# Memory keys and values projected as fill units of the sparse stage, and a new order of weights and norms in the late stage

## The chip, the cores and the metric

The kernel runs on the 8 cores of one Trainium2 chip, as one program with eight sets of inputs. Cores 0 to 3 work on the first batch element, cores 4 to 7 on the second; each core owns 8 of the 32 blocks of 128 tokens (every fourth), and computes keys for all 4096 tokens of its batch element by itself. The metric is the device time in microseconds (us) of the slowest core.

## The reference

One decoder layer. `h = rms_norm(x)`; `h @ w_in` is cut into the columns of three branches and three merge gates; each branch has a SiLU gate:

```
A: u, v, z = gelu(a_u), layer_norm(gelu(a_v)), silu(a_z);  y = u * (tril(W) @ v + b) * z      (8 groups, chunks of 128)
B: score = sum_h w_h * relu(iq_h . ik); keep the 256 best keys of each query (causal);
   softmax attention over them (8 heads of 128, 2 kv heads), times silu(b_z)
M: kvm = rms_norm(mem) @ w_mem_kv;  k = rms_norm(kvm[keys]), v = kvm[values]                   (256 tokens, 4 heads of 256)
   softmax(rms_norm(m_q) . k) @ v, times silu(m_z)
out = x + (sig(g_a)*(A @ w_a) + sig(g_b)*(B @ w_b) + sig(g_m)*(M @ w_m)) @ w_out
```

The model width is 2048, a core has 1024 tokens of its own, and `w_mem_kv` is 2048 x 2048: 1024 columns of keys and 1024 of values.

## The kernel before

There are three stages with a barrier of all engines between them (`stage_end`). The first computes the normalized, transposed activations `hT`, the keys and values of all tokens, the queries (which go to DRAM), and the normalized, transposed memory tokens `memT`.

**The sparse stage** is written out as one list of ticks (`dsa_order`, line 937) that each engine walks through, taking its own part of each tick. For each of the 8 query blocks i there is an index block (`idx_ticks`, line 896) of 8(i+1) steps (two products of 64 rows, a relu of 128 x 1024 on ScalarE, a weighted sum every second step), a bisection for the threshold on VectorE (`dve_bis`, 20 rounds over all scores, line 1131), mask transposes on TensorE (`pe_mask`, line 1162), and attention (`att_ticks`, line 917). The order is idx 0, idx 1, then idx i+2 followed by att i. The masks of block i stand in the first steps of idx i+2; for i = 6 and 7 they stand among fill units.

**Fill units** are projections that have nothing to do with the block at hand and are strewn between its steps, 16 matmuls each, accumulated in bank 5 or 7 (`pe_fill`, line 985). `FILL` (line 880) says how many each index block takes; the last entry is the number around the last two attention blocks: 2 with the masks of block 6, all but the last 2 of the rest after attention 6, and 2 with the masks of block 7. In index blocks 2 and up fill units begin after the eighth step. There are 80: units 0 to 15 the gate of B, 16 to 31 `a_u`, 32 to 47 `a_z`, 48 to 79 the merge gate of B, which goes to DRAM (`g_d`). Their weights come in loads of 256 columns, 1 MB as bf16, cast from float32 on the way, in two buffers `wf` (`pool_fill_w`, line 976). A load serves two units in the gate of B and four elsewhere. GpSimd (POOL) issues load q+2 when TensorE has done the last unit of load q. ScalarE evicts a unit (`act_fill`, line 999), with a wait for the earlier user of its `zr` buffer.

**The late stage** uses four buffers of 2 MB (`wbuf_late`) whose loads POOL issues in its program order; `weights` (line 1301) gives for each its slot, and the event that must have passed. It begins with the memory branch (`pe_mem`, line 1513): key projections of heads 0 and 1, value projection of half the columns, query projections 0 to 3 of half the heads (a unit is two projections of 128 rows x 512 tokens), then keys, values and queries of the other half. Each unit of keys or queries is normalized along the partitions: ScalarE squares both projections (line 1405), TensorE adds them with a matrix of ones (`pe_mnorm`, line 1395), ScalarE takes the logarithm and the exponential (lines 1414, 1416), and VectorE multiplies the projections out of PSUM (line 1424), which frees their banks. `NORMS` (line 1379) is the order in which ScalarE and VectorE do this. `pe_proj` (line 354) and the sums take the 8 PSUM banks in turn, and TensorE waits until the earlier tenant of a bank has been read. Then come logits (`pe_ml`, line 1460), exponentials, value products (`pe_mo`) and SiLU gates, then the gMLP, the merge of the three branches in 96 units and the output projection. `sp_gmlp` loads the gMLP's constants on the SP queue at the start of the late stage.

Of the kernel before, what the change touches and what calls it, by code (L numbers as in the profile page):

```python
# [14 lines left out]
NB = 8  # L15
# [91 lines left out]
class Prog:  # L107
    def __init__(self, nc, table, where, counted):
# [24 lines left out]
        self.GOUT = [self.counter(f"gate{i}_out", 16) for i in range(2)]  # L133
        self.GIN = [self.counter(f"gate{i}_in", 16) for i in range(4)]
# [8 lines left out]
    def declare(self):  # L143
# [25 lines left out]
        self.q_d = self.nc.dram_tensor("q_rows", [NB, 128, 1024], BF16, kind="Internal").ap()  # L169
        self.g_d = self.nc.dram_tensor("gate_rows", [32, 128, 512], BF16, kind="Internal").ap()  # L170
        self.y = self.nc.dram_tensor("y", [NOWN, D], F32, kind="ExternalOutput").ap()

    def plan(self):
# [119 lines left out]
        m.top = n_top  # L293
# [586 lines left out]
    FILL = (2, 4, 5, 6, 8, 9, 11, 12, 23)  # L880
    GATE0 = 48
    NFILL = 80
# [78 lines left out]

    def fill_where(self, u):

        if u < 16:
            return 0, u % 8, slice(u // 8 * 512, (u // 8 + 1) * 512)
        n = u % 16 if u < self.GATE0 else u - self.GATE0
        return min(u // 16, 3), n // 2, slice((n % 2) * 512, (n % 2 + 1) * 512)

    def fill_load(self, u):
        return u // 2 if u < 16 else 8 + (u - 16) // 4  # L970

    def fill_last(self, q):

        return 2 * q + 1 if q < 8 else 16 + 4 * (q - 8) + 3

    def pool_fill_w(self, e, q):
        if q >= 2:
            e.wait_ge(*self.PE.at("fill", self.fill_last(q - 2)))
        else:
            e.wait_ge(*self.DVE.at("k", "xs", 31))  # L980
        col0 = O_BZ + q % 4 * 256 if q < 8 else (O_AU, O_AZ)[q // 4 - 2] + q % 4 * 256 if q < 16 else O_GB + (q - 16) * 256
        src = self.w_in.rearrange("(c p) n -> p c n", p=128)[:, :, col0:col0 + 256]
        e.dma_start(out=self.wf[q % 2], in_=src).then_inc(self.WF[q % 2].mark(q), 16)  # L983

    def pe_fill(self, e, u, k):
        kind, c, hs = self.fill_where(u)
# [7 lines left out]
        wc = c % 2 * 128  # L994
        i = e.matmul(self.bank(self.banks.of(("fill", u))), lhsT=self.wf[self.fill_load(u) % 2][:, k, wc:wc + 128], rhs=self.hT[:, k, hs], start=(k == 0), stop=(k == 15))  # L995
        if k == 15:
            i.then_inc(self.PE.mark("fill", u), 1)

    def act_fill(self, e, u):
        kind, c, hs = self.fill_where(u)  # L1000
        e.wait_ge(*self.PE.at("fill", u))
        if kind == 2 and u >= 34:
            e.wait_ge(*self.POOL.at("gated", u - 2))
        if kind == 3:
            e.wait_ge(*(self.GOUT[u % 2].at(u - 2) if u - 2 >= self.GATE0 else self.POOL.at("gated", u - 2)))
        out = self.BT[:, c, hs] if kind == 0 else self.AT[:, c, hs] if kind == 1 else self.zr[u % 2]
        e.activation(out=out, in_=self.bank(self.banks.of(("fill", u))), func=(AF.Silu, AF.Gelu, AF.Silu, AF.Sigmoid)[kind]).then_inc(self.ACT.mark("filled", u), 1)

    def pool_fill(self, e, u):
        kind, c, hs = self.fill_where(u)  # L1010
        if kind == 2:
            e.wait_ge(*self.ACT.at("filled", u))
            e.tensor_tensor(out=self.AT[:, c, hs], in0=self.AT[:, c, hs], in1=self.zr[u % 2], op=ALU.mult).then_inc(self.POOL.mark("gated", u), 1)

# [11 lines left out]
    def sp_dsa(self, e):  # L1026
# [3 lines left out]
        for kind, i, n in self.dsa_order():  # L1030
# [251 lines left out]
    def pool_dsa(self, e):  # L1282
        for kind, i, n in self.dsa_order():
# [17 lines left out]
    def weights(self):  # L1301
        w = {}
        w["km", 0] = (0, self.w_mkv, 0, ("fill", self.NFILL - 1))
        w["vm", 0] = (1, self.w_mkv, 1024, ("masked", 7))
        w["mq", 0] = (2, self.w_in, O_MQ, ("sum", 7, 63))
        w["km", 1] = (0, self.w_mkv, 512, ("km", "raw", 1, 1))
        w["vm", 1] = (1, self.w_mkv, 1536, ("vm", 0, 1))
        w["mq", 1] = (0, self.w_in, O_MQ + 512, ("km", "raw", 3, 1))
        w["mz", 0] = (1, self.w_in, O_MZ, ("vm", 1, 1))
        w["mz", 1] = (2, self.w_in, O_MZ + 512, ("mq", "raw", 3, 1))  # L1310
        w["av", 0] = (0, self.w_in, O_AV, ("mq", "raw", 7, 1))
        w["av", 1] = (1, self.w_in, O_AV + 512, ("M", "z", 7))
        for q in range(12):
            if q % 3:
                slot = q % 3 - 1
                free = ("A", "v", 7, slot) if q < 3 else ("y", 8 * (q - 3) + 7)
                w["g", q] = (slot, self.w_in, (O_GM, O_GA)[slot] + q // 3 * 512, free)
        for q in range(4):
            w["out", q] = ((3, 0, 1, 3)[q], self.w_out, q * 512, (None, ("y", 87), ("y", 95), ("out", 7))[q])
# [59 lines left out]
    NORMS = [("km", 0), ("km", 1)] + [("mq", u) for u in range(4)] + [("km", 2), ("km", 3)] + [("mq", u) for u in range(4, 8)]  # L1379

    def norm_back(self, site, u):
        n = self.NORMS.index((site, u))
        return self.NORMS[n - 2] if n >= 2 else None

# [33 lines left out]
    def dve_mnorm(self, e, site, u):  # L1418
        n = self.norm_width(site)
        e.wait_ge(*self.ACT.at(site, "rstd", u))  # L1420
        for dc in range(2):
            dst = self.kmT[:, 2 * u + dc, :] if site == "km" else self.mqT[:, 2 * (u // 2) + dc, self.half_of(u)]
            gain = self.col(C_GMK0 + dc) if site == "km" else self.gms[:, dc:dc + 1]
            e.scalar_tensor_tensor(out=dst, in0=self.bank(self.banks.of((site, "raw", u, dc)))[:, 0:n], scalar=gain, in1=self.msd[u % 2][:, 0:n], op0=ALU.mult, op1=ALU.mult).then_inc(self.DVE.mark(site, "n", u, dc), 1)
# [3 lines left out]

    def pe_km(self, e, h):
        if h % 2 == 0:  # L1430
            self.pe_weight(e, "km", h // 2)
        w = self.w_buf("km", h // 2)
        for dc in range(2):
            wc = (h % 2 * 2 + dc) * 128
            self.pe_proj(e, ("km", "raw", h, dc), (self.DVE, "km", "n", h, dc), lambda k: w[:, k, wc:wc + 128], lambda k: self.memT[:, k, :], n=256)

    def pe_vm(self, e, ch):
        self.pe_weight(e, "vm", ch)
        for mt in range(2):
            self.pe_proj(e, ("vm", ch, mt), (self.ACT, "vm", ch, mt), lambda k: self.memT[:, k, mt * 128:(mt + 1) * 128], lambda k: self.w_buf("vm", ch)[:, k, :])  # L1440
# [22 lines left out]
    def pe_mo(self, e, u):  # L1463
# [4 lines left out]
        e.wait_ge(*self.ACT.at("vm", 1, 1))  # L1468
# [520 lines left out]
```

## Time and profile before

| what | us |
|---|---|
| median of three runs | 1939.21 (1938.71 to 2005.43) |
| the profiled execution | 1938.85 |
| its span, slowest core (5) | 1937.3 |
| spans of the other cores | 1910.7 to 1936.7 |
| TensorE busy | 1726.7 (89%) |
| VectorE busy | 923.2 (48%) |
| ScalarE busy | 902.2 (47%) |
| GpSimd busy | 386.4 (20%) |

The span runs from the first to the last instruction of a core. Times in the rows below are counted from its start, on core 5. The busy time of TensorE is modelled for matmuls that overlap, so a row of n matmuls is best read by the start of the next row. PEclk is the clock that TensorE was granted as a share of 2.4 GHz.

### The profile page before, as it was taken

To read this page: it belongs to the slowest core of one execution; us is meant where nothing else is said; L and a number is where in the kernel's file an instruction comes from. 1 tells how busy PE (TensorE), PEld (TensorE's weight loads), DVE (VectorE), ACT (ScalarE), POOL (GpSimd) and SP (SyncE) were. 2 spreads that over 40 slices of the span, in tenths; PEclk is the share of its full clock that TensorE was granted. 3 is DMA by queue.
4 is the path that set the end of the run, shared out by engine and by line. 5 is a ranking of instruction groups with operands and counts; after the bars stand their busy time and mean duration, and the time that the engine had idled before them with its cause. 6 is when DMAs were issued, how large, how long until landed. Compare 5 with 4: busy or idle time off the path is not lost.

```text
span 1937.3 us, 31084 instructions; the slowest of 8 cores (1910.7 to 1937.3 us)
## 1 busy us (share of the span) xinstructions
PE 1726.7 (89%) x10144; PEld 838.2 (43%) x10144; DVE 923.2 (48%) x1426; ACT 902.2 (47%) x1522; POOL 386.4 (20%) x522
## 2 busy tenths in 40 slices
PE   3999999687888989989999978799759999999999
PEld 2777554222323343433554544344324444444444
DVE  3888443387594949679399301022741212121111
ACT  3888336567767787877771542283401010101000
POOL 0344644001101012110000010012523232322100
PEclk8999999788898999989999988899979999999999
DMA  9658872353412303112207646824086545455582
GB/s 198 220 194 217 142 113 64 53 71 55 55 23 33 44 13 44 23 31 42 34 4 124 102 82 99 130 45 76 1 131 98 104 70 105 71 103 126 90 214 77
DMA packets 169737, 170.53 MB, mean 88 GB/s; under 512 B 23920, under 2 KB 155248, under 8 KB 164976
## 3 DMA queue, kind: packets, MB, share of 16 engines
q0 software_dynamic: 122160, 94.87, 34.5%
q1 hardware_dynamic: 42528, 64.21, 10.8%
q10 hardware_dynamic: 4896, 9.46, 1.4%
q8 instruction: 90, 1.47, 0.3%
q14 instruction: 63, 0.52, 0.1%
HBM read 246.60 MB, written 16.78 MB: 136 GB/s over the span
## 4 chain that ended last, share of the span: by engine, by line
PE 70%; DVE 11%; issue 6%; DMA 6%; ACT 5%; POOL 1%; DVEq 0%; ACTq 0%; POOLq 0%; SPq 0%
PE ps L359 41%; PE ps L995 10%; DVE junkb L1131 6%; PE ps L1053 5%; PE ps L1171 3%; PE ps L1187 3%; PE ps L1173 3%; PE ps L1070 2%; ACT relu L1085 2%; DMA wl<-w_in 2%; DMA wkv<-w_in 2%; DMA wbr<-w_m 1%; DVE xs L592 1%; PE ps L446 1%; ACT P L1205 1%
## 5 line engine op out<-in xcount | busy, mean ns | idle before, releaser
L1131 DVE TENSOR_SCALAR_CACHE_REDUCE junkb<-S,bis 128x512 uint8<-128x512 f32 (+7 forms) x160 | 416.9, 2606 | 0.2 <-issue 0.2
L359 PE MATMUL ps<-hT,wl 128*128 128x512 bf16 x1536 | 352.2, 385 | 37.4 <-DMA wl<-w_in 22.2
L995 PE MATMUL ps<-hT,wf 128*128 128x512 bf16 x1280 | 327.5, 389 | 1.4 <-ACT rsum L1220 1.2
L1085 ACT ACTIVATE relu<-ps 128x1024 bf16<-128x1024 f32 x288 | 287.9, 1026 | 64.9 <-PE ps L1070 34.1
L359 PEld LDWEIGHTS ps<-hT,wl 128*128 128x128 bf16 x1536 | 151.9, 99 | 224.9 <-issue 48.9
L1757 ACT ACTIVATE sg<-ps 128x512 f32<-128x512 f32 x64 | 38.2, 597 | 329.0 <-PE ps L359 328.9
L1053 PE MATMUL ps<-ikT,iqb 64*128 64x512 bf16 x576 | 134.2, 463 | 64.0 <-ACT relu L1085 45.5
L1785 DVE TENSOR_TENSOR sg<-ps,sg 128x512 f32<-128x512 f32 x64 | 44.3, 692 | 300.7 <-PE ps L359 282.2
L995 PEld LDWEIGHTS ps<-hT,wf 128*128 128x128 bf16 x1280 | 107.1, 99 | 156.5 <-issue 65.7
L1205 ACT ACTIVATE P<-ps 128x512 bf16<-128x512 f32 x288 | 160.7, 604 | 11.5 <-PE ps L1187 2.1
L1171 PE MATMUL ps<-qb,kT 128*128 128x512 bf16 x288 | 109.7, 381 | 20.6 <-ACT P L1205 20.6
L1053 PEld LDWEIGHTS ps<-ikT,iqb 64*128 64x128 bf16 x576 | 44.0, 140 | 179.9 <-issue 179.6
L359 PE MATMUL ps<-wq,hT 128*128 128x512 bf16 x512 | 115.4, 379 | 0.0
L1187 PEld LDWEIGHTS ps<-Vt,P 128*128 128x128 bf16 x1152 | 87.1, 98 | 64.7 <-issue 6.8
L1187 PE MATMUL ps<-Vt,P 128*128 128x129 bf16 x1152 | 110.0, 221 | 3.7 <-ACT P L1205 3.2
L359 PE MATMUL ps<-wl,mergedT 128*128 128x512 bf16 x512 | 110.7, 379 | 2.6 <-POOL mergedT L1714 2.6
L1173 PE MATMUL ps<-negmT,ident 128*128 128x512 bf16 x288 | 109.8, 381 | 0.0
L359 PE MATMUL ps<-wkv,hTt 128*128 128x320 bf16 (+1 forms) x768 | 99.0, 287 | 0.8 <-DVE ikc L626 0.7
L983 POOL DMA_DIRECT2D wf<-w_in x24 | 28.2, 1177 | 336.3 <-PE ps L1053 172.8
L592 DVE SCALAR_TENSOR_TENSOR xs<-x,xsm,gain 128x2048 bf16<-128x2048 f32 x34 | 81.8, 2405 | 4.1 <-DVE xsm L586 0.9
L359 PEld LDWEIGHTS ps<-wkv,hTt 128*128 128x128 bf16 x768 | 74.1, 98 | 21.2 <-issue 1.8
L359 PEld LDWEIGHTS ps<-wl,mergedT 128*128 128x128 bf16 x512 | 50.0, 98 | 63.2 <-issue 3.0
(199 smaller groups left out, 2083.8 us busy)
## 6 DMA issues: line engine op xcount, KB each, us to landing
x<-xall SPq DMA_DIRECT2D x32, 1024.0 KB, 5.1
wl<-w_in POOLq DMA_DIRECT2D x14, 2048.0 KB, 20.0
wf<-w_in POOLq DMA_DIRECT2D x24, 1024.0 KB, 10.1
wq<-w_in POOLq DMA_DIRECT2D x4, 2048.0 KB, 24.6
wl<-w_mkv POOLq DMA_DIRECT2D x4, 2048.0 KB, 29.8
wl<-w_out POOLq DMA_DIRECT2D x4, 2048.0 KB, 20.7
xo<-xown SPq DMA_DIRECT2D x32, 256.0 KB, 6.6
y<-ot ACTq DMA_DIRECT2D x32, 256.0 KB, 3.3
```

What stands on the lines that cost most here:

```text
L359: i = e.matmul(self.bank(b)[:, 0:n], lhsT=lhs(k), rhs=rhs(k), start=(k == 0), stop=(k == kc - 1))
L592: e.scalar_tensor_tensor(out=self.xs_of(t), in0=self.x[t % 4], scalar=sm[:, 2:3], in1=self.gain, op0=ALU.mult, op1=ALU.mult).then_inc(self ...
L995: i = e.matmul(self.bank(self.banks.of(("fill", u))), lhsT=self.wf[self.fill_load(u) % 2][:, k, wc:wc + 128], rhs=self.hT[:, k, hs], start ...
L1053: m = e.matmul(self.bank(b0 + sub), lhsT=iq, rhs=self.ikT[half, c * 512:(c + 1) * 512], start=True, stop=True)
L1070: m = e.matmul(b[32 * j:32 * j + 32, :], lhsT=self.wsel[:, 4 * i + j, p // 2, :], rhs=self.relu_of(i, n - 1 + j % 2)[:, j // 2, :], start= ...
L1085: e.activation(out=self.relu_of(i, n), in_=self.psum[:, b0:b0 + 2, :], func=AF.Relu).then_inc(self.ACT.mark("relu", i, n), 1)
L1131: e.tensor_scalar(out=self.junkb[:, 0:nk], in0=Sv, scalar1=mid, scalar2=0.5 - TOPK, op0=ALU.is_ge, op1=ALU.add, accum_out=cnt).then_inc(DV ...
L1171: e.matmul(lg4, lhsT=self.kT[:, kvh, kt * 128:(kt + 1) * 128], rhs=self.qb[i % 2][:, 4 * kvh:4 * kvh + 4, :], start=True, stop=False)
L1173: e.matmul(lg4, lhsT=self.ident, rhs=self.negmT[:, kt, :].unsqueeze(1).to_broadcast([128, 4, 128]), start=False, stop=True).then_inc(self. ...
L1187: m = e.matmul(self.bank(4 + 2 * kvh + h // 2)[:, h % 2 * 129:h % 2 * 129 + 129], lhsT=self.Pb[n % 4][:, h * 128:(h + 1) * 128], rhs=self. ...
L1205: e.activation(out=self.Pb[n % 4], in_=self.bank(self.banks.of(("logit", i, n))), func=AF.Exp).then_inc(self.ACT.mark("P", i, n), 1)
L1785: e.tensor_tensor(out=dst, in0=self.bank(self.banks.of(("y", n))), in1=gate, op=ALU.mult).then_inc(self.DVE.mark("gy", n), 1)
```

## The change

Sixteen fill units are new. Units 16 to 23 are the keys of the memory (128 columns of `w_mkv` against the 256 memory tokens: 16 matmuls of 128 x 256), units 24 to 31 its values (128 memory tokens against 256 columns: 16 matmuls of 128 x 256). Their loads come from `w_mkv`, two units to a load. ScalarE copies them to `zr`, and SP stores them to DRAM (`km_d` in float32, `vm_d` in bf16). The later fill units move up by 16, and `FILL` changes from (2, 4, 5, 6, 8, 9, 11, 12, 23) to (2, 4, 6, 10, 14, 10, 12, 13, 25).

In the late stage the projections of keys and values are gone. SP reads `km_d` into a new tile `kmraw` and `vm_d` into `vm` at the start of the stage, ahead of the gMLP's constants. The key norms read `kmraw` instead of PSUM, and stand elsewhere in the order. POOL issues the two halves of the query weights at the first mask of block 7, where the first halves of the key and value weights stood, and in the late stage only the gate weights and `av`; slots are dealt anew.

```diff
-    FILL = (2, 4, 5, 6, 8, 9, 11, 12, 23)
-    GATE0 = 48
-    NFILL = 80
+    FILL = (2, 4, 6, 10, 14, 10, 12, 13, 25)
+    KM0, VM0, AU0, AZ0, GATE0 = 16, 24, 32, 48, 64
+    NFILL = 96
...
     def fill_load(self, u):
-        return u // 2 if u < 16 else 8 + (u - 16) // 4
+        return u // 2 if u < self.AU0 else 16 + (u - self.AU0) // 4
...
+        if kind == "km":
+            i = e.matmul(b[:, 0:256], lhsT=w[:, k, u % 2 * 128:u % 2 * 128 + 128], rhs=self.memT[:, k, :], start=(k == 0), stop=(k == 15))
+        elif kind == "vm":
+            i = e.matmul(b[:, 0:256], lhsT=self.memT[:, k, u % 2 * 128:u % 2 * 128 + 128], rhs=w[:, k, :], start=(k == 0), stop=(k == 15))
...
+            if kind == "km":
+                e.activation(out=z.bitcast(F32), in_=b[:, 0:256], func=AF.Copy).then_inc(self.ACT.mark("filled", u), 1)
+            elif kind == "vm":
+                e.activation(out=z[:, 0:256], in_=b[:, 0:256], func=AF.Copy).then_inc(self.ACT.mark("filled", u), 1)
...
+            if kind == "km":
+                e.dma_start(out=self.km_d[u - self.KM0], in_=z.bitcast(F32)).then_inc(self.GOUT[u % 2].mark(u), 16)
+            elif kind == "vm":
+                c = (u - self.VM0) // 2 * 256
+                e.dma_start(out=self.vm_d[u % 2][:, c:c + 256], in_=z[:, 0:256]).then_inc(self.GOUT[u % 2].mark(u), 16)
...
-                self.pool_weight(e, "km", 0)
-                self.pool_weight(e, "vm", 0)
+                self.pool_weight(e, "mq", 0)
+                self.pool_weight(e, "mq", 1)
...
+        w["mq", 0] = (1, self.w_in, O_MQ, ("masked", 7))
+        w["mq", 1] = (0, self.w_in, O_MQ + 512, ("fill", self.NFILL - 1))
+        w["mz", 0] = (2, self.w_in, O_MZ, ("sum", 7, 63))
+        w["mz", 1] = (1, self.w_in, O_MZ + 512, ("mq", "raw", 3, 1))
         w["av", 0] = (0, self.w_in, O_AV, ("mq", "raw", 7, 1))
+        w["av", 1] = (2, self.w_in, O_AV + 512, ("M", "z", 7))
...
-    NORMS = [("km", 0), ("km", 1)] + [("mq", u) for u in range(4)] + [("km", 2), ("km", 3)] + [("mq", u) for u in range(4, 8)]
+    NORMS = [("mq", 0), ("mq", 1), ("km", 0), ("km", 1), ("mq", 2), ("mq", 3), ("km", 2), ("km", 3)] + [("mq", u) for u in range(4, 8)]
...
     def pe_mem(self, e):
+        self.pe_mq(e, 0)
         self.pe_otr(e, NB - 1, 1)
+        self.pe_mq(e, 1)
+        self.pe_mnorm(e, "mq", 0)
+        self.pe_mq(e, 2)
+        self.pe_mnorm(e, "mq", 1)
         self.pe_mnorm(e, "km", 0)
+        self.pe_mq(e, 3)
         self.pe_mnorm(e, "km", 1)
+        self.pe_mnorm(e, "mq", 2)
+        self.pe_mq(e, 4)
         self.pe_mnorm(e, "mq", 3)
         self.pe_mnorm(e, "km", 2)
+        self.pe_mq(e, 5)
         self.pe_mnorm(e, "km", 3)
+        self.pe_mnorm(e, "mq", 4)
+        self.pe_mq(e, 6)
+        self.pe_mnorm(e, "mq", 5)
+        self.pe_mq(e, 7)
+        self.pe_mnorm(e, "mq", 6)
         self.pe_ml(e, 0)
         self.pe_mnorm(e, "mq", 7)
...
     def act_mem(self, e):
+        for n, (site, u) in enumerate(self.NORMS):
+            self.act_msq(e, site, u)
+            if n == 0:
+                self.act_ot(e, NB - 1, 1)
+            else:
+                self.act_mrs(e, *self.NORMS[n - 1])
...
+    def sp_mem(self, e):
+        e.dma_start(out=self.kmraw, in_=self.km_d.rearrange("u p n -> p u n")).then_inc(self.KV.mark("km"), 16)
+        e.dma_start(out=self.vm, in_=self.vm_d.rearrange("m p n -> p m n")).then_inc(self.KV.mark("all"), 16)
```

## Rows read from the trace of the kernel before

**Rows 1.** Windows by stage, core 5: stretch, length, busy us of engines, PEclk, DMA share
```profile
345.00:1134.00 789.00, 699.21 (x4396) 305.00 (x4396) 549.24 (x753) 548.90 (x774) 79.47 (x70) 0.95 0.31 46
1134.00:1261.00 127.00, 96.53 (x480) 49.10 (x480) 13.52 (x23) 28.39 (x53) 10.19 (x9) 0.85 0.75 117
```

**Rows 2.** Waits of the sparse stage: total us, times, longest
```profile
DVE negmT L1152 <- PE ps L1162: 125.4, 20, 24.7
...
PE ps L1053 <- ACT relu L1085: 45.5, 55, 1.9
...
PE ps L1162 <- DVE negc L1144: 1.8, 2, 1.2
```

**Rows 3.** Timeline around the last bisection: start, us, engine, line, operation
```profile
1017.74 27.57 PE L995 MATMUL ps<-hT,wf 128*128 128x512 bf16 x127
...
1077.91 0.61 PE L1162 MATMUL ps<-ident,negc 128*128 128x128 bf16 x8 [0.66 <-DVE negc L1144]
```

**Rows 4.** The chain that ended last, two of its waits for late weights
```profile
1148.32 19.34 DMA wl<-w_in
...
1417.61 27.10 DMA wbr<-w_m
```

**Rows 5.** Timeline of TensorE in the late opening, and its DMA issues
```profile
1136.00 10.05 PE L359 MATMUL ps<-memT,wl 128*128 128x256 bf16 x64 [3.08 <-POOLq L348]
...
1167.90 16.33 PE L359 MATMUL ps<-hT,wl 128*128 128x512 bf16 x64 [11.71 <-DMA wl<-w_in]
...
1184.49 7.07 PE L359 MATMUL ps<-hT,wl 128*128 128x512 bf16 x32
...
1199.17 3.66 PE L359 MATMUL ps<-memT,wl 128*128 128x256 bf16 x32
...
1226.97 15.81 PE L359 MATMUL ps<-hT,wl 128*128 128x512 bf16 x64 [10.51 <-DMA wl<-w_in]
...
1257.73 1.03 PE L1460 MATMUL ps<-mqT,kmT 128*128 128x512 bf16 x4
...
wl<-w_mkv POOLq DMA_DIRECT2D x2, 2048.0 KB, 34.1
...
lnb<-lnb SPq DMA_DIRECT2D x1, 512.0 KB, 7.1
```

**Rows 6.** Timeline of the norms on ScalarE, VectorE and TensorE
```profile
1184.87 0.68 ACT L1414 ACTIVATE msd<-ps,cols 128x512 f32<-128x512 f32 x1
...
1186.38 1.41 DVE L1424 SCALAR_TENSOR_TENSOR mqT<-ps,gms,msd 128x512 bf16<-128x512 f32 x2 [28.14 <-ACT msd L1416]
...
1216.07 0.40 PE L1395 MATMUL ps<-msq,ones 128*128 128x256 bf16 x2 [2.19 <-DVE kmT L1424]
...
1216.62 0.47 ACT L1414 ACTIVATE msd<-ps,cols 128x256 f32<-128x256 f32 x1 [1.39 <-PE ps L1395]
...
1217.70 0.87 DVE L1424 SCALAR_TENSOR_TENSOR kmT<-ps,cols,msd 128x256 bf16<-128x256 f32 x2 [1.49 <-ACT msd L1416]
```

**Rows 7.** Timeline of blocks 3 and 7; windows of blocks 3, 4 from first fill to mask
```profile
469.53 0.65 PE L1053 MATMUL ps<-ikT,iqb 64*128 64x512 bf16 x2 [1.90 <-ACT relu L1085]
...
865.71 0.44 PE L1053 MATMUL ps<-ikT,iqb 64*128 64x512 bf16 x2
...
868.50 0.44 PE L1053 MATMUL ps<-ikT,iqb 64*128 64x512 bf16 x2
...
458.86:500.65 41.79, 37.35 (x185) 11.97 (x186) 38.01 (x71) 27.35 (x32) 3.50 (x3) 0.91 0.43 55
531.66:584.90 53.24, 47.53 (x248) 15.80 (x250) 49.36 (x73) 36.47 (x43) 2.34 (x2) 0.97 0.19 24
```

**Rows 8.** A load of a fill buffer: the wait, the landings of all, DMA share between
```profile
432.09 0.38 PE L995 MATMUL ps<-hT,wf 128*128 128x512 bf16 x1 [0.19 <-DMA wf<-w_in]
...
DMA to landing us min/median/max: 9.1/10.1/16.6
...
421.64:432.09 10.45, 10.26 (x54) 3.58 (x54) 9.20 (x23) 7.05 (x10) 1.14 (x1) 1.00 0.79 102
```

More of the change, by code:

```diff
@@ L993, in pe_fill @@
                 e.wait_ge(*before[0].at(*before[1:]))
-        wc = c % 2 * 128
-        i = e.matmul(self.bank(self.banks.of(("fill", u))), lhsT=self.wf[self.fill_load(u) % 2][:, k, wc:wc + 128], rhs=self.hT[:, k, hs], start=(k == 0), stop=(k == 15))
+        w, b = self.wf[self.fill_load(u) % 2], self.bank(self.banks.of(("fill", u)))
+        if kind == "km":
[3 more added lines that the diff above has]
+        else:
+            wc = c % 2 * 128
+            i = e.matmul(b, lhsT=w[:, k, wc:wc + 128], rhs=self.hT[:, k, hs], start=(k == 0), stop=(k == 15))
@@ L996, in pe_fill, with zr_user @@
         if k == 15:
             i.then_inc(self.PE.mark("fill", u), 1)
+    def zr_user(self, u):
+        v = u - 2
+        while v >= 0 and self.fill_kind(v) in ("bz", "au"):
+            v -= 2
+        return v if v >= 0 else None
     def act_fill(self, e, u):
-        kind, c, hs = self.fill_where(u)
+        kind, (c, hs) = self.fill_kind(u), self.fill_where(u)
+        b = self.bank(self.banks.of(("fill", u)))
         e.wait_ge(*self.PE.at("fill", u))
-        if kind == 2 and u >= 34:
-            e.wait_ge(*self.POOL.at("gated", u - 2))
@@ L1383, in norm_back, with raw_of @@
         return self.NORMS[n - 2] if n >= 2 else None
+    def raw_of(self, site, u, dc):
+        return self.kmraw[:, 2 * u + dc, :] if site == "km" else self.bank(self.banks.of((site, "raw", u, dc)))
     def norm_width(self, site):
@@ L1423, in dve_mnorm @@
             gain = self.col(C_GMK0 + dc) if site == "km" else self.gms[:, dc:dc + 1]
-            e.scalar_tensor_tensor(out=dst, in0=self.bank(self.banks.of((site, "raw", u, dc)))[:, 0:n], scalar=gain, in1=self.msd[u % 2][:, 0:n], op0=ALU.mult, op1=ALU.mult).then_inc(self.DVE.mark(site, "n", u, dc), 1)
+            e.scalar_tensor_tensor(out=dst, in0=self.raw_of(site, u, dc), scalar=gain, in1=self.msd[u % 2][:, 0:n], op0=ALU.mult, op1=ALU.mult).then_inc(self.DVE.mark(site, "n", u, dc), 1)
     def half_of(self, u):
         return slice((u % 2) * 512, (u % 2 + 1) * 512)
[L1429 to L1440, printed above, removed]
     def pe_mq(self, e, u):
@@ L1544, in act_mem @@
             self.act_gate_unit(e, "M", n)
-    def act_vm(self, e, ch):
-        for mt in range(2):
-            e.wait_ge(*self.PE.at("vm", ch, mt))
-            e.activation(out=self.vm[:, mt, ch * 512:(ch + 1) * 512], in_=self.bank(self.banks.of(("vm", ch, mt))), func=AF.Copy).then_inc(self.ACT.mark("vm", ch, mt), 1)
     def act_mexp(self, e, u):
```

117 lines of the change are left out of this document (48 added, 69 removed).

## The prediction

> **What bounds the kernel now.** The windows by stage come first [rows 1]: of the 1937.3 us, 789 belong to the sparse stage, 127 to the opening of the late stage (projections and norms of the memory branch), and from there TensorE is busy without a break except around 1420 us. The change touches only the sparse stage and the opening of the late stage.
>
> In the sparse stage the reader should ask who waits for whom. VectorE waited 125.4 us for TensorE's mask transposes, up to 24.7 us at once, while TensorE waited for VectorE only 1.8 us [rows 2]. So TensorE's order of instructions sets the pace and VectorE's bisections are hidden, with one exception: beside the last bisection TensorE has attention block 6 and 19 fill units, and it stands before the last masks, at 1077.91, only 0.66 us too early [rows 3]. There both engines are level.
>
> In the opening of the late stage TensorE is busy 96.5 of 127 us at a mean clock of 0.85 [rows 1]. The chain of waits names a wait for the query weights of the memory branch, 19.34 us from issue on (and a second like it), and another, 27.10 us, that lies behind the gMLP [rows 4]. TensorE itself stood idle 11.71 and 10.51 us before the first two [rows 5].
>
> **Late stage: what goes.** From the first matmul at 1136.00 to the first logits at 1257.73 are 121.7 us [rows 5]. Its parts: sixteen query projections, at 7.34 us per unit of two with its two sums of squares (1184.49 to 1199.17 are two units), 58.7 us, or 58.3 since the last sum lies after the logits; key projections 8 x 16 matmuls at 3.49/32 = 0.109 us = 14.0; value projections 64 matmuls at 0.217 (27.57/127 [rows 3]) = 13.9; key sums of squares and a transpose 1.1; idle 11.71 + 10.51 + twice 2.19 [rows 6] (waits for a bank of the key norms) = 26.6; and matmuls at the lower clock, whose rows end 0.15 us late by the modelled end: the first 64 take 9.9 us where 64 x 0.109 = 7.0 is due, the 64 after the first weight wait 16.2 where 13.9 is due, those after the second 15.7: 2.9 + 2.3 + 1.8 = 7.0. The sum is 121.3 against 121.7.
> After the change 58.3 + 1.1 remain, and the 2.9 us of low clock at the start, since the idle 3.08 us before 1136 stays: 62.3 us. Both halves of the query weights are issued during the last masks and last fill, like the two w_mkv loads now; the gate weights (mz) are issued at about 1148, where mq stands now, behind the same transpose; even with the 34.1 us of the slowest group of loads [rows 5] they land at 1182, and they are needed at about 1210. The keys and values come back on the SP queue: 1.5 MB ahead of the four gMLP loads, whose 2 MB were there 7.1 us after issue [rows 5], so at about 1148; ScalarE reaches them at about 1154 and TensorE needs their squares at about 1161. If this cover were gone, ScalarE would stand at the square with the query norms queued behind it, and TensorE behind their banks.
>
> **Late stage: what the new order adds.** PSUM banks go round by eight. In the old order a query unit takes three (two projections, one sum), and nothing waited in the second half. In the new order a key norm takes a fourth per unit, so unit 4 needs the banks of unit 2, whose sum of squares is issued immediately ahead of unit 4. From that moment, with the times of [rows 6]: 0.55 us until ScalarE starts on the key sum (1216.07 to 1216.62), 1.08 for its logarithm and exponential (to 1217.70), 1.1 for the two squares of unit 3 that stand ahead in its order, 1.51 for the logarithm and exponential of unit 2 (1184.87 to 1186.38), 0.7 for the first half of VectorE's 1.41: 4.94 us. TensorE is ready after 2 x 0.109 + 2 x 0.217 = 0.65 us and waits 4.3. Unit 6 against unit 4 is the same, 4.3 us. Unit 5 against unit 3 has only its own logarithm and exponential ahead: 0.6 + 1.51 + 0.7 - 0.65 = 2.2 us. Unit 7 takes its second bank 3.45 us later and doesn't wait. That is 10.8 us. What a short wait does to the clock: after the 11.71 us wait 2.3 us were lost, so it was at half for 4.6 us; after one of 1.90 us at 469.53 two products took 0.65 instead of 0.44 us [rows 5, 7]; but after the 2.19 us wait the sum took 0.40 us, as at full clock [rows 6]. I take 3.5 us for the three, bounds 0 and 6. The opening becomes 62.3 + 10.8 + 3.5 = 76.6 us, and the gain is 45 us. Bounds: 59 if the banks never bind, 42 if each wait costs full clock.
> [...]
>
> **Sparse stage: what is added.** Sixteen fill units more, of half width: 16 x 16 matmuls x 0.109 = 27.9 us, or eight full units of 3.47. By stretches, in full units: index blocks 2 to 7 get one more each (block 3: 4 full and 6 half for 6; block 4: 4 full and 10 half for 8), the stretch behind attention 6 two more.
> The tail: two units, 6.9 us less the 0.66 us of wait = 6.3 us. VectorE is level there, so nothing hides it.
> Blocks 5, 6, 7: does a unit more vanish in waits? A pair of index steps in block 7 takes 2.79 us with 7 fill matmuls [rows 7], so 0.64 us per step beside its fills. Block 4 from first fill to its mask (531.66 to 584.90) takes 53.2 us: 32 x 0.64 + 128 x 0.217 = 48.3, and 4.9 of waits for relu [rows 7]. Such waits come behind the evictions of fill units, about 0.5 us each, so a unit brings its own and fills none up. A unit costs 3.7: 11 us for three blocks, 4 for block 2. The other bound: all 45.5 us of relu waits [rows 2] stand open and 21 us of the matmuls vanish there; the evictions speak against it.
> Blocks 3 and 4 have a second limit, the two weight buffers. A load of 1 MB now serves two units of half width. It was issued at 421.64 and the unit that needed it started at 432.09 after a 0.19 us wait [rows 8]: 10.4 us, in which the DMA engines were busy 0.79, so a second load in flight lands some 8.3 us after the first. Two half units take 4.8 steps x 0.64 + 3.5 + 1.0 = 7.6 us in block 3. Counting from the first fill of block 3: full pairs end at 11.1 and 22.1; the first key pair (loaded by 21.5) at 29.7; the second waits until 32.5, a stall of 2.8, and ends at 40.1; the third lands at 32.5 + 8.3 = 40.8 and ends at 48.4. With half a us for the clock 49 against 41.8 now: 7 us. Block 4 (pairs of 7.4): 7.4, 14.8; the third pair waits until 17.8 (3.0), ends at 25.2; the fourth waits until 26.1 (0.9), ends at 33.5; the fifth waits until 35.6 (2.1), ends at 43.0; then four full units at 5.4: 64.6, with 1.5 us for clock 66 against 53.2. Part of it is eviction waits of copies (0.38 us) cheaper than those of 0.60, so I take 12 us. Without stalls the two blocks cost 3.5 to 5 us each.
> The Trainium skill ("DMA: Bandwidth & Descriptors", on the anatomy of one DMA) gives 2.0 us plus the bytes over 436 GB/s; by its figures, with the 2 MB that are read as float32, a load would take an estimated 6.8 us and never stall the pairs, and the sum would be 9 us lower. The row has 10.4, so the row decides.
> Sum: 4 + 7 + 12 + 11 + 6.3 = 40 us. The stores to DRAM are 128 KB or less, as the gate rows now, on SP, which has only query loads beside them; ScalarE's copies go beside 0.6 us functions; POOL issues eight loads instead of four. I price these at nothing; their cover is the relu pace, and without it they would cost 16 x 0.4 = 6 us.
>
> **Forecast.** 40 us more, 45 us less: -5 us. Everything behind 1257 us moves as it stands; the 27.10 us wait stays, since the merge's weights are issued behind the gMLP in the same order. The profiled execution took 1938.85 us with a span of 1937.3 on the slowest core; the median is 1939.21. So 1934 us.
>
> **Rivals.**
> A, faster: neither the banks nor the weight buffers bind. Gain 59, cost 4 + 4 + 4 + 11 + 6.3 = 29, less some 5 us of relu waits filled: -35, 1904 us. For it: the relu waits in blocks 3 and 4; against: the bank cycle follows from the code, and load 10.4 against 7.6 us. Chance 0.17.
> B, slower: the loads pace blocks 3 and 4 one after another. If a second load in flight waits its full 10.4 us, the third pair of block 3 starts at 42.9 instead of 40.8, and block 4 stalls four times: 71 to 73 us. This adds 11 us, and the bank waits at full clock cost 2.5 more: about 1948. It decides from stalls of some 12 us in all, where cost passes gain. For it: loads of 16.6 us at the longest [rows 8]; against: the busy share of 0.79. Chance 0.18.
> C, the new order waits for keys and values instead: should they land like the weight loads, 34 us after 1136, TensorE stands 9 us: 1943. Against it the 7.1 us of the neighbours. Chance 0.05.
> The forecast has 0.60, with 1922 to 1946 as its own range. 1905 to 1950 takes in most of A and B. About 2% (39 us) is what a measurement of this kernel tells from no change: faster by more is the far part of A with low clock avoided too, 0.12; slower by more needs B with stalls in every block, 0.04; the rest 0.84.
>
> **What would show it.** From the first late matmul to the first logits about 77 us, with no wait for weights and two waits of about 4 us for VectorE's query norms; 62 would be A. Mask of block 3 some 10 us and of block 4 some 23 us later than 500.65 and 584.90, with TensorE waits for wf of about 3 us; last masks near 1117. The forecast is wrong if the sparse stage grows by less than 28 or more than 50 us, or the opening shrinks by less than 40.

## The result and the profile after

The changed kernel takes 1950.88 us (median of 20 runs, 1943.08 to 2175.41), the kernel before 1941.5 in the same series: ratio 1.0046, 95% interval 1.0035 to 1.0057, so about 9 us slower. In some runs (three of these 20) the cores of one die had a lower granted clock and took longer; the ratios leave those out. The forecast was 5 us faster (1934 us, range to 1950), so the time lies just outside the range and the sign is wrong. The profiled execution took 1954.0 us; its slowest core is core 2 (1952.4 us), and core 5, the slowest before, is next with 1949.3. Both kernels are compared on core 5 here, so that each row has its partner on the same core.

Windows of core 5 after the change: index blocks 2 to 7, each from the first mask transposes in its steps (they are those of the block two before) to the product that adds its own causal mask; then the tail up to the late stage; then the late opening. Columns as in [rows 1].

```profile
402.11:440.62 38.51, 35.97 (x180) 12.25 (x182) 33.26 (x79) 23.25 (x27) 2.28 (x2) 0.87 0.59 77
455.36:511.23 55.87, 47.91 (x287) 20.81 (x286) 49.51 (x91) 35.29 (x43) 5.78 (x5) 0.89 0.53 70
529.66:604.75 75.09, 62.20 (x385) 29.09 (x385) 61.66 (x93) 44.45 (x56) 6.93 (x6) 0.84 0.60 81
631.18:709.79 78.61, 70.12 (x360) 23.24 (x360) 70.28 (x88) 53.08 (x61) 3.50 (x3) 0.89 0.21 28
740.51:835.77 95.26, 84.46 (x429) 27.94 (x428) 85.06 (x94) 63.70 (x73) 15.16 (x13) 0.89 0.26 34
872.20:968.20 96.00, 88.76 (x481) 30.30 (x481) 86.74 (x82) 72.93 (x83) 11.73 (x10) 0.96 0.29 42
968.20:1188.09 219.89, 205.08 (x1500) 115.19 (x1493) 124.47 (x118) 124.84 (x223) 20.10 (x18) 1.00 0.38 61
1188.09:1264.97 76.88, 66.59 (x282) 28.79 (x283) 11.98 (x20) 21.91 (x45) 3.44 (x3) 0.89 0.52 103
```

The same stretches of the kernel before, same core (its opening took 121.73 us, [rows 5]):

```profile
401.04:435.62 34.58, 32.55 (x163) 10.84 (x167) 29.95 (x72) 22.68 (x26) 2.28 (x2) 0.85 0.46 59
450.16:500.65 50.49, 43.92 (x225) 14.47 (x224) 44.77 (x81) 34.34 (x39) 4.64 (x4) 0.88 0.35 45
522.67:584.90 62.23, 54.65 (x292) 18.70 (x292) 54.90 (x84) 43.75 (x50) 3.49 (x3) 0.93 0.16 21
611.37:681.90 70.53, 63.71 (x346) 21.72 (x345) 62.64 (x80) 54.08 (x61) 4.65 (x4) 0.94 0.24 31
713.08:793.09 80.01, 73.94 (x413) 25.52 (x413) 71.98 (x78) 61.99 (x71) 16.36 (x14) 0.99 0.23 30
829.32:922.24 92.92, 85.44 (x465) 28.79 (x465) 83.65 (x82) 72.38 (x82) 8.19 (x7) 0.95 0.24 38
922.24:1136.00 213.76, 198.23 (x1467) 111.98 (x1460) 126.36 (x118) 123.53 (x221) 18.96 (x17) 1.00 0.37 60
```

Subtract the lengths: +3.9, +5.4, +12.9, +8.1, +15.3, +3.1 for blocks 2 to 7, +6.1 for the tail. Forecast were 4, 7, 12, 3.7, 3.7, 3.7 and 6.3. The other stretches of the sparse stage give back 2.6, so the late stage begins 52.1 us later (1188.09 against 1136.00), where 40 were forecast. The opening is 44.9 us shorter, where 45 were forecast. What lies behind it is 4.7 us longer (684.3 against 679.6), where nothing was forecast. 12.1 + 0.1 + 4.7 = 16.9 us lie between the forecast of 5 us less and the 12 us more of core 5.

The other cores differ. The late stage begins 39.3 us later on core 0, 60.0 later on core 2, and in between on the rest. The opening is shorter by 34.6 to 42.9 us on the other seven cores, as it took only 109.5 to 119.6 us there before. So 40 us for the sparse stage is what core 0 shows, and 45 us for the opening what core 5 shows; the time that counts is that of the slowest core.

There are two things to see in these windows. Blocks 5 and 6, which got one full unit of 3.47 us each like block 7, grew by 8.1 and 15.3. And the granted clock fell: from 0.99 to 0.89 in block 6, from 0.94 to 0.89 in block 5.

The waits of TensorE in the sparse stage after, core 5 (total, times, longest), answer to [rows 2]:

```profile
PE ps L1094 <- ACT relu L1126: 44.8, 55, 2.0
...
PE ps L1006 <- DMA wf<-w_mkv: 9.8, 2, 4.9
...
PE ps L1004 <- DMA wf<-w_mkv: 3.7, 1, 3.7
```

The loads of w_mkv stop TensorE three times, 13.5 us in all (forecast: five times, 9.5 us: 2.8, 0.7, 3.0, 0.9 and 2.1). The waits for relu are as large as before in total, but not where they were: in block 6 they rose from 4.9 to 10.3 us, in block 5 from 6.2 to 8.2. This is the timeline of TensorE there:

```profile
785.61 0.44 PE L1094 MATMUL ps<-ikT,iqb 64*128 64x512 bf16 x2 [0.68 <-ACT relu L1126]
...
790.66 1.04 PE L1009 MATMUL ps<-hT,wf 128*128 128x512 bf16 x4
792.38 0.44 PE L1094 MATMUL ps<-ikT,iqb 64*128 64x512 bf16 x2 [0.68 <-ACT relu L1126]
```

and this is ScalarE in the same microseconds:

```profile
790.52 0.60 ACT L1037 ACTIVATE zr<-ps 128x512 bf16<-128x512 f32 x1 [1.61 <-PE ps L1009]
791.01 1.94 ACT L1126 ACTIVATE relu<-ps 128x1024 bf16<-128x1024 f32 x2
```

From 785.61 to 792.38 stand four index steps with four fill matmuls each: exactly one fill unit of 16. The unit ends in the same phase of the steps each time; ScalarE idles 1.61 us until it may evict the unit, evicts it in 0.60, and does the relu that TensorE needs only then. From 785.61 to the end of the block every unit costs 0.68 us of standing, eight times, 6.77 us apart; in the first half of the block stand four waits of other lengths, the longest 2.0 us. Block 6 has 48 steps behind its eighth, where fills begin, and got 12 units; block 5 has 40 and got 10: four matmuls a step, in both. Before they had 11 and 9, which makes 3.67 and 3.6.

The late opening, TensorE on core 2, answers to [rows 5, 6]:

```profile
1190.88 8.54 PE L363 MATMUL ps<-hT,wl 128*128 128x512 bf16 x31 [3.05 <-POOLq L352]
...
1226.07 8.36 PE L363 MATMUL ps<-hT,wl 128*128 128x512 bf16 x31 [3.97 <-DVE mqT L1466]
1234.26 0.81 PE L1434 MATMUL ps<-msq,ones 128*128 128x512 bf16 x4
1237.41 7.07 PE L363 MATMUL ps<-hT,wl 128*128 128x512 bf16 x31 [2.34 <-DVE mqT L1466]
...
1249.11 8.75 PE L363 MATMUL ps<-hT,wl 128*128 128x512 bf16 x32 [3.97 <-DVE mqT L1466]
...
1265.46 1.03 PE L1489 MATMUL ps<-mqT,kmT 128*128 128x512 bf16 x4
```

No wait for weights is left, and units 4, 5 and 6 wait for a bank: 3.97, 2.34 and 3.97 us (forecast 4.3, 2.2, 4.3). After the waits of 3.97 the 31 or 32 matmuls take 8.36 and 8.75 us instead of 7.07, after the one of 2.34 they take 7.07. On core 5 the same three waits stand, and the opening takes 76.9 us instead of 74.6, at a clock of 0.89 instead of 0.93. The keys and values were there 6.2 and 7.6 us after their issue, so nothing waited for them.

### The profile page after: what moved, and what is told of

It is laid out like the page before. It is cut to its first block, busy times and chain, and to the rows that moved or that the text cites. A ratio compares the mean times of both kernels' runs of the same rounds, so it can differ in the third digit from the quotient of the medians.

```text
span 1952.4 us, 31147 instructions; the slowest of 8 cores (1914.7 to 1952.4 us)
## 1 busy us (share of the span) xinstructions
PE 1727.7 (88%) x10054; PEld 845.2 (43%) x10208; DVE 921.5 (47%) x1426; ACT 901.1 (46%) x1533; POOL 391.3 (20%) x526
## 4 chain that ended last, share of the span: by engine, by line
PE 67%; DVE 11%; issue 7%; DMA 7%; ACT 6%; POOL 1%; DVEq 0%; ACTq 0%; POOLq 0%; SPq 0%
PE ps L363 38%; PE ps L1009 10%; DVE junkb L1172 5%; PE ps L1094 4%; DMA wbr<-w_m 3%; PE ps L1214 3%; PE ps L1228 3%; PE ps L1212 3%; ACT relu L1126 2%; DMA wkv<-w_in 2%; PE ps L1111 2%; DMA wf<-w_mkv 1%; DVE xs L596 1%; PE ps L450 1%; DVE bis L1174 1%
## 5 line engine op out<-in xcount | busy, mean ns | idle before, releaser
L1009 PE MATMUL ps<-hT,wf 128*128 128x512 bf16 x1234 | 315.7, 390 | 7.8 <-issue 4.0
L1246 ACT ACTIVATE P<-ps 128x512 bf16<-128x512 f32 x288 | 160.3, 605 | 10.4 <-PE ps L1228 1.3
L1212 PE MATMUL ps<-qb,kT 128*128 128x512 bf16 x259 | 98.1, 379 | 15.3 <-ACT P L1246 15.2
L1193 DVE COPY negmT<-ps 128x1024 bf16<-128x1024 bf16 (+1 forms) x20 | 12.8, 638 | 180.7 <-PE ps L1203 180.7
## 6 DMA issues: line engine op xcount, KB each, us to landing
wf<-w_mkv POOLq DMA_DIRECT2D x8, 1024.0 KB, 12.1
```

The source lines that it names most:

```text
L1009: i = e.matmul(b, lhsT=w[:, k, wc:wc + 128], rhs=self.hT[:, k, hs], start=(k == 0), stop=(k == 15))
L1212: e.matmul(lg4, lhsT=self.kT[:, kvh, kt * 128:(kt + 1) * 128], rhs=self.qb[i % 2][:, 4 * kvh:4 * kvh + 4, :], start=True, stop=False)
L1246: e.activation(out=self.Pb[n % 4], in_=self.bank(self.banks.of(("logit", i, n))), func=AF.Exp).then_inc(self.ACT.mark("P", i, n), 1)
```

## The experiments

**The late stage alone.** The changed late stage stands on the sparse stage of before: 80 units, no key or value units. The keys and values of the memory are not computed at all; the norms and products read other data of the same shape.

```diff
-    FILL = (2, 4, 6, 10, 14, 10, 12, 13, 25)
-    KM0, VM0, AU0, AZ0, GATE0 = 16, 24, 32, 48, 64
-    NFILL = 96
+    FILL = (2, 4, 5, 6, 8, 9, 11, 12, 23)
+    KM0, VM0, AU0, AZ0, GATE0 = 16, 16, 16, 32, 48
+    NFILL = 80
...
-        e.dma_start(out=self.kmraw, in_=self.km_d.rearrange("u p n -> p u n")).then_inc(self.KV.mark("km"), 16)
...
+        e.dma_start(out=self.kmraw, in_=self.w_mkv[0:1024, 0:256].rearrange("(u p) n -> p u n", p=128)).then_inc(self.KV.mark("km"), 16)
...
```

> The late stage of the change on the sparse stage of before: 80 fill units, no keys and values of the memory are projected at all (the key norms and the value products read other data of the same shape). If the late stage gives back what the two traces show between the first late matmul and the first logits (121.7 us before, 74.6 after), the time falls by 45 to 49 us, to about 1893 us, ratio 0.976, and two waits of about 4 us and one of 2.3 us for VectorE's query norms stand in it. The rival, that part of this gain is lost behind the opening (to the loads of the merge, which then come closer together), gives less than 40 us.

Measured: 1900.85 us, ratio 0.9781 (0.9753 to 0.9809), 42.5 us faster than before. The opening took 78.0 us on core 0 and 75.2 on core 5. That is less than the 45 to 49 us expected, though the interval (37 to 48 us) reaches into them. They set the opening of core 5 before against that of core 2 after; core by core the opening gives less. The late half of the forecast stands in the main.

**The sparse stage alone.** The changed sparse stage with all 96 units, and behind it the late stage of before, which projects keys and values once more. The edit puts the old lines of the diff back from `weights` down, and the two late loads of keys and values out:

```diff
-        w["mq", 0] = (1, self.w_in, O_MQ, ("masked", 7))
+        w["km", 0] = (0, self.w_mkv, 0, ("fill", self.NFILL - 1))
...
-        self.sp_mem(e)
```

> The sparse stage of the change in front of the late stage of before: the 16 new fill units are computed and stored, and the late stage projects the keys and values once more, from their own weights. If the two halves of the change add up, the time rises by 50 to 58 us, to about 1995 us, ratio 1.028, since the change as a whole is 9 us slower and its late stage 45 to 49 us shorter. If the prediction's 40 us for the sparse stage were right and the loss stood elsewhere, ratio 1.021.

Measured: 1988.76 us, ratio 1.0243 (1.0211 to 1.0275), 47 us slower than before (41 to 53). The 50 to 58 us expected were missed: 47 lies half way between them and the 40 of the prediction. The two halves add to about +5, the whole is +9. By these two runs the sparse stage costs some 7 us more than forecast on the slowest core (12 on core 5 above) and the late stage gives some 2 less. The time alone hardly separates 47 from 40; the windows of the blocks do.

**One unit moved.** The kernel before, with one fill unit taken from block 7 to block 6. Block 6 then has 12 units in 48 steps, with no load of w_mkv anywhere near.

```diff
-    FILL = (2, 4, 5, 6, 8, 9, 11, 12, 23)
+    FILL = (2, 4, 5, 6, 8, 9, 12, 11, 23)
```

> The kernel before with one fill unit moved from index block 7 to index block 6: 12 units in 48 steps, exactly 4 matmuls to a step, and 11 in 56. Nothing else changes, the work is the same. Theory (evictions in step): where exactly 4 fill matmuls fall to each index step, every unit ends at the same place, ScalarE evicts it between two relus, and TensorE waits 0.68 us for the relu behind it in each unit, while with 11 units the waits are shorter. Block 6 grows by 3.5 us of matmuls and by 4 to 7 us of waits, block 7 shrinks by 3.5 to 4.5: the time rises by 4 to 7 us, ratio 1.002 to 1.0035. Rival (a unit costs the same everywhere): block 6 +3.7, block 7 -3.7, ratio 1.000.

Measured: 1948.14 us, ratio 1.0034 (1.0017 to 1.0051): 7 us slower, with the same work in all. Blocks 6 and 7 on core 2:

```profile
712.67:800.44 87.77, 77.37 (x429) 27.04 (x428) 79.29 (x86) 62.37 (x72) 17.51 (x15) 0.99 0.28 37
836.87:927.08 90.21, 81.63 (x449) 27.23 (x449) 81.22 (x78) 71.94 (x81) 7.02 (x6) 0.96 0.25 39
```

The waits for relu in block 6, TensorE:

```profile
PE ps L1053 <- ACT relu L1085: 9.9, 13, 2.0
```

and two of them in the timeline, one period apart:

```profile
763.84 0.44 PE L1053 MATMUL ps<-ikT,iqb 64*128 64x512 bf16 x2 [0.68 <-ACT relu L1085]
...
770.61 0.44 PE L1053 MATMUL ps<-ikT,iqb 64*128 64x512 bf16 x2 [0.68 <-ACT relu L1085]
```

The kernel before had 80.0 us and 4.9 us of such waits in this block, on core 5 and at the same clock. The unit's matmuls are 3.5 us, the waits are 5.0 more; together they cover the 7.8. The 0.68 and the period of 6.77 are those of the changed kernel. So the pattern comes from the count alone, not from keys, values or their loads. Block 7 did not give back the 3.5 to 4.5 us expected of it: with one unit fewer it took 90.2 us on core 2 where it had 91.5, as its relu waits rose from 5.9 to 7.8 us. Had it given back its 3.5 us, the rise would be an estimated 4 us instead of 7.

**Off four matmuls a step.** The changed kernel, with two units taken from block 7 and one more given to blocks 5 and 6 each: 4.4, 4.33 and 3.14 matmuls a step.

```diff
-    FILL = (2, 4, 6, 10, 14, 10, 12, 13, 25)
+    FILL = (2, 4, 6, 10, 14, 11, 13, 11, 25)
```

> The changed kernel with 11, 13, 11 fill units in index blocks 5, 6, 7 in place of 10, 12, 13: 4.4, 4.33 and 3.14 matmuls to a step, none of them 4. Same work and same total. Theory (evictions in step): blocks 5 and 6 lose the wait of each unit though each takes one unit more, and the three blocks together shrink by 8 to 13 us, to about 1941 us, ratio 0.999 to the kernel before. Rival (a unit costs the same everywhere, the surplus of block 6 is low clock that the stalls of blocks 3 and 4 leave behind): no change, ratio 1.0046.

Measured: 1935.86 us, ratio to before 0.9966 (0.9943 to 0.9989), 15 us faster than the changed kernel, where 8 to 13 were expected. Windows of blocks 5 and 6, core 5:

```profile
632.71:707.30 74.59, 70.03 (x376) 24.65 (x376) 66.49 (x84) 53.73 (x62) 3.49 (x3) 0.95 0.22 29
738.43:827.22 88.79, 82.58 (x444) 28.92 (x444) 79.64 (x86) 64.35 (x74) 17.48 (x15) 0.96 0.28 37
```

Each block has a unit more than in the changed kernel, and is 4.0 and 6.5 us shorter. Its relu waits in block 6 are 4.3 us instead of 10.3, and the granted clock is back at 0.95 and 0.96. Block 7, with two units fewer, is 6.0 us shorter.

**Half the loads.** The changed kernel, with one load for every four key or value units, as the full units have it. Only every other 256 columns of w_mkv are read, and each is used twice, so half of the keys and values are left out.

```diff
-        return u // 2 if u < self.AU0 else 16 + (u - self.AU0) // 4
+        return u // 2 if u < 16 else 8 + (u - 16) // 4
...
-        dram = self.w_mkv if 8 <= q < 16 else self.w_in
...
+        dram = self.w_mkv if 8 <= q < 12 else self.w_in
...
```

> The changed kernel with four half units to a load in place of two: only every other 256 columns of w_mkv are read, so keys and values come from half the weights, while every matmul, eviction and store stays. Theory (the loads pace blocks 3 and 4): the two stalls of 4.9 us and the one of 3.7 us are gone and blocks 3 and 4 shrink by 12 to 16 us together; if the low clock that follows a stall goes too, later blocks gain 2 to 4 more. The time falls by 12 to 18 us against the changed kernel, ratio 0.995 to 0.998 to the kernel before. Rival (the PE order in these blocks is bound by ScalarE's relus and evictions, and the wait for weights only stands where another would): less than 5 us, ratio above 1.002.

Measured: 1929.26 us, ratio to before 0.9949 (0.9933 to 0.9964), 19 us faster than the changed kernel (expected: 12 to 18). Windows of blocks 3, 4, 5 and 6, core 5:

```profile
449.51:500.20 50.69, 47.58 (x286) 20.61 (x286) 44.93 (x81) 35.19 (x43) 4.64 (x4) 0.87 0.42 59
518.82:579.60 60.78, 57.80 (x386) 28.08 (x385) 53.66 (x80) 44.26 (x56) 4.64 (x4) 0.93 0.45 66
606.03:684.40 78.37, 69.34 (x360) 23.31 (x360) 70.06 (x88) 53.09 (x61) 3.51 (x3) 0.91 0.21 28
715.11:804.60 89.49, 77.61 (x429) 27.08 (x428) 80.54 (x86) 63.69 (x73) 15.16 (x13) 0.98 0.27 36
```

Block 3 falls from 55.9 to 50.7 us and block 4 from 75.1 to 60.8, together 19.5, as much as the whole run gains. Block 4 is then 1.5 us shorter than before the change, with a full unit more in it: its relu waits are 2.3 us, where the kernel before had 7.6. The kernel before had 8 units in the 32 steps of block 4 and 6 in the 24 of block 3, four matmuls a step there too. The half units broke that pattern; whether by their length or by the larger number of matmuls to a step (7 and 6.7) is not separated. Block 5 keeps its 78.4, as it keeps its count. Block 6 keeps its count as well and takes 89.5 at a clock of 0.98 on core 5, where it took 95.3 at 0.89. But that isn't shown to be the edit's doing: core 7, the slowest of this run, has

```profile
718.50:813.80 95.30, 84.26 (x428) 27.77 (x428) 85.15 (x94) 63.73 (x73) 15.17 (x13) 0.89 0.26 34
```

and in the changed kernel cores 0 and 6 had 0.98 in block 6 without the edit.

**Both causes taken away.** Half the loads, and the quotas 11, 13, 11.

> The changed kernel with both single edits at once: one load per four key or value units (every other 256 columns of the weights are read) and the fill quotas of blocks 5, 6, 7 at 11, 13, 11. Against the changed kernel the first alone gave -19 us and the second -15. Theory: two separate causes, stalls of the loads in blocks 3 and 4 and the step-locked evictions in blocks 5 and 6, so the gains add: some -34 us, 1913 to 1920 us, block 6 from first mask transposes to masks at about 88 us instead of 95 and block 4 at about 61. Rival: the gain of the half loads beyond the 13.5 us of stalls, and the gain of the quotas, are one thing (a later stretch at half clock that either edit avoids): then the two together give less than 28 us, 1923 us or more.

Measured: 1916.16 us, ratio to before 0.9855 (0.9771 to 0.9939, a wide interval). By the medians it is 35 us faster than the changed kernel, and the sum of the two was 34. On core 5 block 4 took 60.7 us and block 6 86.9 at a clock of 0.99, as the theory of two causes had it. The interval of the ratio, some 16 us to either side, is too wide to throw out the rival's 28 us by the time alone; the median lies below its 1923.

**The order of sums in the late opening.** The changed kernel, with a key sum behind query units 2, 4, 6 and 7 instead of behind 2, 3, 4 and 5, and the logits waiting for the keys of their own head alone.

```diff
+        for u in range(1, 8):
+            self.pe_mq(e, u)
+            self.pe_mnorm(e, "mq", u - 1)
+            if u in (2, 4, 6, 7):
+                self.pe_mnorm(e, "km", (2, 4, 6, 7).index(u))
...
```

The buffers of squares and scales are dealt by the place in the order instead of the unit's number, to fit it.

> The changed kernel with the sums of squares of the keys placed behind query units 2, 4, 6 and 7, behind the sum of the queries, so that no unit takes the banks of the one whose sum is issued just ahead of it; logits wait only for the keys of their own head. Same work. Theory (banks): the waits of 4.0, 2.3 and 4.0 us and about 3 us of low clock go, the opening of the late stage becomes 62 to 64 us where 74.6 were, and the time falls by 10 to 13 us against the changed kernel, ratio 0.998 to 0.9995 to before. Rival (VectorE and ScalarE are the pace of the norms and the waits move to the logits): opening 70 us or more, ratio above 1.002.

Measured: 1936.03 us, ratio to before 0.9971 (0.9959 to 0.9983), 14.6 us faster than the changed kernel (expected: 10 to 13). The opening, TensorE on core 4:

```profile
1187.81 8.54 PE L363 MATMUL ps<-hT,wl 128*128 128x512 bf16 x31 [3.05 <-POOLq L352]
...
1251.16 1.03 PE L1492 MATMUL ps<-mqT,kmT 128*128 128x512 bf16 x3 [2.34 <-DVE mqT L1469]
```

These two rows are the only ones with a wait in the stretch: 63.4 us, where this core had 74.6 in the changed kernel, with one wait of 2.34 left before the logits. The bank waits were real, and another order of the key sums removes them.

**The good parts together.** The new order of sums, with the quotas 11, 13, 11; and with quotas that keep every block from 3 to 7 off four matmuls a step and hold fewer key and value units in blocks 3 and 4:

```diff
-    FILL = (2, 4, 6, 10, 14, 10, 12, 13, 25)
+    FILL = (2, 4, 6, 7, 10, 11, 14, 17, 25)
...
```

> The changed kernel with both: fill units 11, 13, 11 in index blocks 5 to 7 (the version that was 5 us faster than before) and the sums of the keys moved as in the run on banks. If the two gains add up: about 15 + 11 us below the changed kernel, 1925 us, ratio 0.991. If TensorE's earlier start into the gates is lost at the wait for the merge's weights: 1936, ratio 0.997.

> As the run with both, but FILL is (2, 4, 6, 7, 10, 11, 14, 17, 25): the half units are spread over blocks 3, 4 and 5 with 4.67, 5 and 4.4 matmuls to a step, and blocks 6 and 7 take 14 and 17 units (4.67 and 4.86 to a step). Nowhere do exactly 4 fall to a step. Pairs of half units last about 8.6 us in place of 7.1, so against a load of 11.3 us the stalls shrink from 13.5 to about 8 us; total work is the same. Theory: another 4 to 7 us below the run with both, about 1919 us, ratio 0.989. If units beyond 4 matmuls a step cost more than their matmuls (fewer relus to hide behind), it is equal to the run with both or slower.

Measured: 1921.47 us, ratio 0.9902 (0.9889 to 0.9915), and 1916.22 us, ratio 0.9873 (0.9858 to 0.9888). In the first the two gains add up (15 and 14.6, together 29). The second is the best version that does the whole work, some 24 us faster than the kernel before. TensorE's waits in it, core 5:

```profile
PE ps L1094 <- ACT relu L1126: 35.2, 49, 2.1
...
PE ps L1004 <- DMA wf<-w_mkv: 7.9, 2, 4.1
```

The relu waits fall from 44.8 to 35.2 us on this core. The stalls for w_mkv (7.9 us for keys, 2.5 for values) fall from 13.5 to 10.4 us, not to the 8 expected.

## Why the prediction was wrong, by its own steps

**Late stage: right on core 5, 2 to 10 us too much on the others.** The opening was forecast at 76.6 us and took 74.6 on core 2 and 76.9 on core 5. All three bank waits came where they were placed, within 0.4 us each. On their clock: the two long ones are followed by a slow stretch (1.3 and 1.7 us), the one of 2.34 us is not. The 3.5 us taken for the three were 3.0. The gain of 45 us was worked out from core 5, whose opening was the longest before; on the other cores the gain is 34.6 to 42.9 us. A slip in the sum of the old opening changes nothing: with the 58.3 us that the text chooses its parts make 120.9, not 121.3.

**Tail and block 2: right**, 6.1 and 3.9 us for 6.3 and 4. Block 7 has 3.1 for 3.7 on core 5, but that is in part luck: core 5 had a low clock there before (0.95, and 92.9 us). On core 0, at 0.99 before and 1.00 after, the same unit cost 2.7 us.

**Blocks 3 and 4: right in size, not in their parts.** 18.3 us on core 5 for 19. The stalls for the loads were 13.5 us, not 9.5. The forecast let each load in flight land 8.3 us after the one before it, and a load alone 10.4 after its issue. On core 5 loads in flight landed 5.9 to 7.2 us after the one before, but the three on which TensorE stood landed 10.8, 11.1 and 11.4 us after their issue, and on core 2 the three of the longest waits 12.1, 12.2 and 12.1. On core 2 the two blocks take 58.1 and 78.1 us, that is 2.2 and 3.0 more than on core 5. Against it stood a gain that wasn't forecast, the broken pattern of both blocks: their relu waits fell from 6.0 and 7.6 us to 2.7 and 2.4. Rival B was right that the loads cost more here, but not by its mechanism (a second load in flight waiting its full 10.4 us), and its price of 11 us beyond the forecast isn't found there.

**Blocks 5 to 7: the step that failed.** "A unit costs 3.7: 11 us for three blocks" took the price of a unit to be the same wherever it stands. Measured are 8.1, 15.3 and 3.1, together 26.5 us. In block 6 that is 3.5 of matmuls, 5.4 of relu waits, and 6.4 that are left; one unit moved shows the first two by themselves, at full clock. The 6.4 go with the granted clock. Core 0 of the changed kernel has 0.98 in this block and takes 5.8 us less for the same work:

```profile
729.81:819.24 89.43, 77.64 (x430) 27.11 (x428) 80.48 (x86) 63.65 (x73) 15.18 (x13) 0.98 0.27 36
```

The same in block 5: 78.6 us at 0.89 on core 5, 74.0 at 0.98 on core 1. Why the clock falls there stays open. With 10 and 12 units in blocks 5 and 6 it was 0.89 in block 6 on 15 of the 32 cores of four profiled executions (six in the changed kernel, three with the sparse stage alone, five with the new order of sums, one with half the loads) and 0.98 on the others. With 11 and 13 units it was 0.95 or more on all 24 cores of three. So the quotas bear on it, and within one program it differs from core to core; no run here separates more.

**A unit's price at one clock.** At 0.99 block 6 took 80.0 us with 11 units (before), 87.8 with 12 (one unit moved), 87.0 with 13 (off four, core 3) and 89.4 with 14 (best version, core 5): the twelfth unit costs 7.8 us, the thirteenth nothing. In block 7, also at 0.99, the way from 12 units (before, core 0) to 17 (best version, core 5) costs 13.9 us, 2.8 a unit, less than its own 3.47 us of matmuls, as the relu waits fell from 5.7 to 3.1. So "a unit brings its own and fills none up", said of these waits, failed in both directions.

The evidence was in the trace of before. Its blocks 3 and 4 have 6 units in 24 steps and 8 in 32, and for block 4 the forecast counted 4.9 us of relu waits there without asking why they came evenly. TensorE of the kernel before, core 5:

```profile
561.97 0.44 PE L1053 MATMUL ps<-ikT,iqb 64*128 64x512 bf16 x2 [0.63 <-ACT relu L1085]
...
568.72 0.44 PE L1053 MATMUL ps<-ikT,iqb 64*128 64x512 bf16 x2 [0.66 <-ACT relu L1085]
...
575.43 0.44 PE L1053 MATMUL ps<-ikT,iqb 64*128 64x512 bf16 x2 [0.63 <-ACT relu L1085]
```

One wait every 6.7 us, once per unit. Whoever divides the units of each block by its steps, before and after, finds the two blocks that the change brings to this count, and the two that it takes from it. The prediction's own sign of being wrong, more than 50 us for the sparse stage, was met with the 52.1 us of core 5.

**Behind the opening: 4.7 us, in part open.** "Everything behind 1257 us moves as it stands" held within 5 us on core 5. TensorE's wait for the merge's weights rose there from 15.1 to 17.7 us, which is 2.5 of the 4.7. The rest is within the scatter: from the first logits to the end the eight cores of the kernel before took 672.2 to 686.1 us, those of the changed kernel 673.0 to 687.0. No run tells what sets it.

**Rivals.** C was out: the keys and values landed within 8 us. A's two halves were both real gains, but neither came by itself: the banks stop binding with another order of sums (63.4 us where A had 62 for the opening with its low clock), and the buffers stop binding with half the loads. The 1904 us of A are not reached by any run that computes the keys and values.

## What to carry to other kernels

Where units of one loop are strewn into the steps of another, divide them: if a unit ends in the same phase of the neighbour's steps each time, a small wait repeats with every unit, and the price of one more unit can be twice its matmuls (7.8 us for the twelfth unit here) or nothing (the thirteenth). So price an added unit by its place, not by its length. Where the time is that of the slowest of eight cores, read a change on all of them: a price taken from one core, at that core's clock, need not be that of the next. Where a work unit is halved, ask which resource it still takes whole: here each pair of half units took a full weight load, and each key sum a full PSUM bank.

## What the runs showed of the hardware that was not expected

Cores that run the same program were granted different clocks in the same stretch: in block 6 of the changed kernel 0.89 on core 5 and 0.98 on core 0, at 95.3 and 89.4 us for the same instructions. The slowest core of a run is often one with the lower clock, here and with half the loads. A stretch of index steps and fills with waits of 0.68 us every 6.77 us ran at a granted clock of 0.99 when one unit was moved, so waits this short don't bring the clock down by themselves. And the two values are those of a core in one execution, not of a version: with half the loads core 5 had 0.98 in block 6, and core 7 had 0.89.
